# Weight loads issued as ring slots come free, and the LayerNorm's affine part as two VectorE operations

### What is the reference?

```python
proj = jnp.einsum("bsd,de->bse", x, w_in[l])              # D = 2048
q, k, v, gate_b, gate_c, h = jnp.split(proj, split_pts, axis=-1)
q = rope(q, positions); k = rope(k, positions)            # 16 and 2 heads of 64
attn = sliding_window_gqa(q, k, v, attn_sinks[l])         # window 128
conv = gate_b * causal_depthwise_conv(gate_c * h, short_conv_w[l])
mix = jnp.concatenate([attn, conv], axis=-1)
x = layer_norm(DEEPNORM_ALPHA * x + mix @ w_out[l], ln1_g[l], ln1_b[l])
u = causal_depthwise_conv(x @ ffn_w_up[l], ffn_conv_w[l]) # 2 x 5632 columns
a, g = jnp.split(u, 2, axis=-1)
y = (jax.nn.silu(a) * g) @ ffn_w_down[l]
x = layer_norm(DEEPNORM_ALPHA * x + y, ln2_g[l], ln2_b[l])
# layer_norm(x, g, b): (x - mean) * rsqrt(var + 1e-5) * g + b, in float32
```

### What does the change do?

The order of all weight loads is written down in advance as `plan`. A load is no longer issued where its weights are first used: whenever a user of weights has been put into the queues (`ring_release`), all loads of the plan whose slots have then been released are put into GpSimd's queue. The order of the loads and the number of slots stay.

In the LayerNorm, the normalisation on ScalarE, the product with `ln_g` on VectorE, the sum with `ln_b` on GpSimd and the small product of mean and 1/deviation are replaced by two `scalar_tensor_tensor` on VectorE: (z - mean) * g, and then times 1/deviation plus b.

```diff
--- before.py
+++ after.py
@@ -282,17 +282,54 @@
             bank_ctr[0] += 1
             return b
 
-        ring_cur = [0]
-
-        def ring_load(src_ap, nhs, shape):
-            if nhs == 2 and ring_cur[0] % 2 == 1:
-                ring_cur[0] += 1
-            slot = ring_cur[0] % NHS
-            ring_cur[0] += nhs
-            keys = ["ring%d" % (slot + i) for i in range(nhs)]
-            v = ringview(slot, shape)
-            P.dma("pool", "s_ring%d" % slot, v, src_ap, reads=(), writes=keys)
-            return v, keys
+        plan = []
+        for u_ in range(NU):
+            for j in range(5 + 2 * ACH + 3 * CCH):
+                plan.append((("win", j), win_d[j], 1, [KC, 128]))
+            for n_ in range(ND):
+                plan.append((("wout", n_), wout_d[n_], 2, [KC, NW]))
+            for q_ in range(FQ):
+                for cq_ in range(CQ):
+                    plan.append((("wup", q_ * CQ + cq_, 0), wup_d[q_ * CQ + cq_, 0], 1, [KC, 128]))
+                    plan.append((("wup", q_ * CQ + cq_, 1), wup_d[q_ * CQ + cq_, 1], 1, [KC, 128]))
+                for n_ in range(ND):
+                    plan.append((("wdn", q_, n_), wdn_d[q_, n_], 2, [CQ, NW]))
+        ring = {"ni": 0, "ng": 0, "cur": 0, "owner": [None] * NHS, "done": set(), "info": {}}
+
+        def ring_try_issue():
+            while ring["ni"] < len(plan):
+                j = ring["ni"]
+                _tag, src, nhs, shape = plan[j]
+                cur_ = ring["cur"]
+                if nhs == 2 and cur_ % 2 == 1:
+                    cur_ += 1
+                slot = cur_ % NHS
+                owners = [ring["owner"][slot + i] for i in range(nhs)]
+                if any(o is not None and o not in ring["done"] for o in owners):
+                    break
+                keys = ["ring%d" % (slot + i) for i in range(nhs)]
+                v = ringview(slot, shape)
+                P.dma("pool", "s_ring%d" % slot, v, src, reads=(), writes=keys)
+                for i in range(nhs):
+                    ring["owner"][slot + i] = j
+                ring["info"][j] = (v, keys)
+                ring["cur"] = cur_ + nhs
+                ring["ni"] += 1
+
+        def ring_get(tag):
+            j = ring["ng"]
+            if j >= ring["ni"]:
+                ring_try_issue()
+            assert j < ring["ni"], "ring stalled"
+            assert plan[j][0] == tag, ("weight plan mismatch", plan[j][0], tag)
+            ring["ng"] += 1
+            v, keys = ring["info"][j]
+            return v, keys, j
+
+        def ring_release(*js):
+            for j in js:
+                ring["done"].add(j)
+            ring_try_issue()
 
         def mm_group(outap, pairs, reads, writes):
             def fn(e, outap=outap, pairs=pairs):
@@ -331,15 +368,12 @@
                                                                        op0=ALU.add), reads=[kmv], writes=[ksd])
             P.op("act", lambda e, lnsd=lnsd: e.activation(out=lnsd, in_=lnsd, func=AF.Sqrt), reads=[ksd], writes=[ksd])
             P.op("dve", lambda e, lnrs=lnrs, lnsd=lnsd: e.reciprocal(out=lnrs, in_=lnsd), reads=[ksd], writes=[krs])
-            P.op("dve", lambda e, lnnm=lnnm, lnmv=lnmv, lnrs=lnrs: e.scalar_tensor_tensor(
-                out=lnnm, in0=lnmv[:, 0:1], scalar=-1.0, in1=lnrs, op0=ALU.mult, op1=ALU.mult),
-                reads=[kmv, krs], writes=[knm])
-            P.op("act", lambda e, lnnm=lnnm, lnrs=lnrs: e.activation(out=zrow, in_=zrow, func=AF.Identity, bias=lnnm, scale=lnrs),
-                 reads=[zkey, krs, knm], writes=[zkey])
-            P.op("dve", lambda e: e.tensor_tensor(out=zrow, in0=zrow, in1=ln_g, op=ALU.mult),
-                 reads=[zkey, "lnp"], writes=[zkey])
-            P.op("pool", lambda e: e.tensor_tensor(out=zrow, in0=zrow, in1=ln_b, op=ALU.add),
-                 reads=[zkey, "lnp"], writes=[zkey])
+            P.op("dve", lambda e, lnmv=lnmv: e.scalar_tensor_tensor(out=zrow, in0=zrow, scalar=lnmv[:, 0:1], in1=ln_g,
+                                                                    op0=ALU.subtract, op1=ALU.mult),
+                 reads=[zkey, kmv, "lnp"], writes=[zkey])
+            P.op("dve", lambda e, lnrs=lnrs: e.scalar_tensor_tensor(out=zrow, in0=zrow, scalar=lnrs, in1=ln_b,
+                                                                    op0=ALU.mult, op1=ALU.add),
+                 reads=[zkey, krs, "lnp"], writes=[zkey])
             if want_bf16:
                 xb = ln_xb2[sl]
@@ -372,8 +406,8 @@
             rope_ctr = [0]
 
             def rope_chunk(j0, dst, dkey, lo):
-                wa, ka = ring_load(win_d[j0], 1, [KC, 128])
-                wb, kb = ring_load(win_d[j0 + 1], 1, [KC, 128])
+                wa, ka, ja_ = ring_get(("win", j0))
+                wb, kb, jb_ = ring_get(("win", j0 + 1))
                 for (t0, n) in tiles(lo, TX, TILE):
                     b1, b2 = nb(), nb()
                     proj_group(wa, ka, t0, n, b1)
@@ -389,10 +423,11 @@
                     dd = dst[:, t0 - lo:t0 - lo + n]
                     P.op("pool", lambda e, dd=dd, n=n, r0=r0, r1=r1: e.tensor_tensor(out=dd, in0=r0[:, 0:n], in1=r1[:, 0:n], op=ALU.add),
                          reads=["rs%d" % si, "rs%d" % (si + 1)], writes=[dkey])
+                ring_release(ja_, jb_)
             for kv in range(2):
                 rope_chunk(2 * kv, krot[:, kv, :], "krot%d" % kv, 0)
-            wv, kvk = ring_load(win_d[4], 1, [KC, 128])
+            wv, kvk, jv_ = ring_get(("win", 4))
...
-                wC, kC = ring_load(win_d[j0], 1, [KC, 128])
-                wH, kH = ring_load(win_d[j0 + 1], 1, [KC, 128])
-                wB, kB_ = ring_load(win_d[j0 + 2], 1, [KC, 128])
+                wC, kC, jC_ = ring_get(("win", j0))
+                wH, kH, jH_ = ring_get(("win", j0 + 1))
+                wB, kB_, jB_ = ring_get(("win", j0 + 2))
...
```

More of the change, by code:

```diff
@@ L412, in build_program @@
                     reads=["ps%d" % b], writes=["vaug"])
+            ring_release(jv_)
             for j in range(ACH):
@@ L428, in build_program @@
                          reads=["ps%d" % b2, "cs"], writes=["chbuf"])
+                ring_release(jC_, jH_)
                 w0, w1, w2 = (scw[:, 3 * cc_ + k:3 * cc_ + k + 1] for k in range(3))
@@ L443, in build_program @@
                         op=ALU.mult), reads=["ps%d" % b, "cacc"], writes=["mix%d" % (ACH + cc_)])
+                ring_release(jB_)
             pt_ctr = [0]
@@ L535, in build_program @@
             for n_ in range(ND):
-                wo, wok = ring_load(wout_d[n_], 2, [KC, NW])
+                wo, wok, jo_ = ring_get(("wout", n_))
                 for i in range(NB + 1):
@@ L544, in build_program @@
                          reads=["ps%d" % b, "z%d" % i], writes=["z%d" % i])
+                ring_release(jo_)
             P.handoff(K_MIX, K_LN)
@@ L580, in build_program @@
                     ch = q * CQ + cq
-                    wa, wak = ring_load(wup_d[ch, 0], 1, [KC, 128])
-                    wg, wgk = ring_load(wup_d[ch, 1], 1, [KC, 128])
+                    wa, wak, jwa_ = ring_get(("wup", ch, 0))
+                    wg, wgk, jwg_ = ring_get(("wup", ch, 1))
                     us = ch % 2
@@ L596, in build_program @@
                              reads=["ps%d" % b2], writes=["ub%d1" % us])
+                    ring_release(jwa_, jwg_)
                     for (ub_, ac, ag_, uk, ak) in ((ua, acc_a, 0, "ub%d0" % us, "acca"), (ug, acc_g, 1, "ub%d1" % us, "accg")):
@@ L611, in build_program @@
                 for n_ in range(ND):
-                    wd, wdk = ring_load(wdn_d[q, n_], 2, [CQ, NW])
+                    wd, wdk, jd_ = ring_get(("wdn", q, n_))
                     for i in range(NB):
@@ L625, in build_program @@
                                  reads=["ps%d" % b, zk], writes=[zk])
+                    ring_release(jd_)
             if u + 1 < NU:
```

### What did one profiled run look like?

The page is one execution under the profiler, slowest core; times in us unless marked ns, Lnnn a source line. Parts: engine busy times, 40 slices in busy tenths (PEclk is TensorE's granted clock), DMA queues, the critical chain, the costliest instruction groups (busy, mean ns, idle before and its releaser), DMA issues.

```text
span 3898.4 us, 58869 instructions; the slowest of 8 cores (3866.9 to 3898.4 us)
## 1 busy us (share of the span) xinstructions
PE 3117.1 (80%) x22800; PEld 2137.3 (55%) x22800; DVE 1448.5 (37%) x2284; ACT 610.8 (16%) x959; POOL 413.4 (11%) x463
## 2 busy tenths in 40 slices
PE   2778988915999999999347799886189999999990
PEld 1434545803676676767323345476156867768670
DVE  0111243233534445354521123423345354453545
ACT  0000032033202112021100000410322020220202
POOL 1111000022000000000221100000310000000003
PEclk9889976957999999999678899588589999999995
DMA  5225323204344353443532253041053443435322
GB/s 94 39 44 87 55 44 109 42 13 73 64 76 77 59 88 66 81 76 56 135 84 37 39 98 65 13 131 33 0 96 54 86 72 65 86 59 88 70 46 108
DMA packets 60171, 263.76 MB, mean 68 GB/s; under 512 B 7296, under 2 KB 7680, under 8 KB 52480
## 3 DMA queue, kind: packets, MB, share of 16 engines
q0 software_dynamic: 52560, 213.18, 31.3%
q1 hardware_dynamic: 7344, 46.82, 3.3%
HBM read 456.35 MB, written 16.78 MB: 121 GB/s over the span
## 4 chain that ended last, share of the span: by engine, by line
PE 77%; DMA 7%; DVE 6%; ACT 3%; issue 3%; POOL 3%; SPq 0%; DVEq 0%; POOLq 0%; ACTq 0%
PE ps L302 71%; DMA arena<-w_in 3%; DVE arena L339 2%; POOL arena L341 2%; PE ps L465 2%; ACT arena L337 2%; DMA arena<-xtm 1%; DMA arena<-xT 1%; DVE arena L326 1%; DMA arena<-ln 1%; PE ps L457 1%; ACT arena L345 1%; DVE arena L503 1%; PE ps L458 1%; POOL arena L390 1%
## 5 line engine op out<-in xcount | busy, mean ns | idle before, releaser
L302 PE MATMUL ps<-arena 128*128 128x256 bf16 (+4 forms) x20608 | 2865.0, 302 | 364.3 <-DMA arena<-w_in 194.8
L302 PEld LDWEIGHTS ps<-arena 128*128 128x128 bf16 x20608 | 1973.7, 98 | 1255.0 <-issue 426.2
L600 DVE TENSOR_SCALAR arena<-arena 128x1024 f32<-128x1024 f32 x176 | 133.8, 760 | 573.1 <-ACT arena L593 573.1
L624 DVE TENSOR_TENSOR arena<-arena,ps 128x256 f32<-128x256 f32 x384 | 161.8, 421 | 317.1 <-PE ps L302 317.1
L593 ACT ACTIVATE arena<-ps 128x342 f32<-128x342 f32 x264 | 119.3, 452 | 858.5 <-PE ps L302 858.5
L561 PE MATMUL ps<-arena 128*128 128x128 bf16 x288 | 33.6, 309 | 262.4 <-ACT arena L345 262.4
L602 DVE SCALAR_TENSOR_TENSOR arena<-arena 128x1024 f32<-128x1024 f32 x176 | 226.1, 1285 | 19.1 <-DVE arena L600 0.9
L605 DVE SCALAR_TENSOR_TENSOR arena<-arena 128x1024 f32<-128x1024 f32 x176 | 226.0, 1284 | 18.8 <-DVE arena L602 0.5
L341 POOL TENSOR_TENSOR arena<-arena 128x2048 f32<-128x2048 f32 x34 | 152.9, 4498 | 446.9 <-DVE arena L339 446.9
L110 POOL DMA_DIRECT2D arena<-w_up x176 | 93.8, 537 | 939.1 <-PE ps L302 939.1
L595 ACT ACTIVATE arena<-ps 128x342 f32<-128x342 f32 x264 | 120.8, 458 | 439.7 <-PE ps L302 439.7
(11 more groups left out here) (52 smaller groups left out, 1150.2 us busy)
## 6 DMA issues: line engine op xcount, KB each, us to landing
arena<-w_up POOLq DMA_DIRECT2D x176, 512.0 KB, 5.9
arena<-w_in POOLq DMA_DIRECT2D x90, 512.0 KB, 7.1
arena<-w_down POOLq DMA_DIRECT2D x64, 704.0 KB, 6.6
arena<-xtm SPq DMA_DIRECT2D x18, 1024.0 KB, 16.4
arena<-w_out POOLq DMA_DIRECT2D x16, 1024.0 KB, 8.7
out<-arena SPq DMA_DIRECT2D x16, 1024.0 KB, 3.9
arena<-xT POOLq DMA_DIRECT2D x16, 640.0 KB, 6.3
arena<-ln SPq DMA_DIRECT2D x8, 1024.0 KB, 5.0
```

Of the source, the lines that this page charges most:

```text
L302: ins = e.matmul(outap, l, r, start=(i == 0), stop=(i == n - 1))
L600: P.op("dve", lambda e, ub_=ub_, ac=ac, w2=w2: e.tensor_scalar(out=ac, in0=ub_[:, 2:2 + T], scalar1=w2, scalar2=None, op0=ALU.mult), reads ...
L624: P.op("dve", lambda e, zs=zs, b=b: e.tensor_tensor(out=zs, in0=zs, in1=ps[:, b, 0:NW], op=ALU.add), reads=["ps%d" % b, zk], writes=[zk])
```

### What were the times without the change?

| what | us |
|---|---|
| the two timed runs | 3892.4 and 4195.88, median 4044.14 |
| the profiled execution, its time | 3899.98 |
| its span on the slowest core | 3898.4 |
| spans of the 8 cores | 3866.9 to 3898.4 |
| TensorE matmuls busy | 3117.1 (80%) |
| VectorE busy | 1448.5 (37%) |
| ScalarE busy | 610.8 (16%) |
| GpSimd busy | 413.4 (11%) |

### Did it help?

The edit saved 7.3% of the run time.

The kernel with the change takes 3611.52 us as the median of all its runs, the kernel before 3983.02 us; both medians mix in runs in which a part of the chip ran slower, and the comparison leaves those out. The ratio is 0.9271 (95% interval 0.926 to 0.9283): 284 us less, faster. The profiled execution has a span of 3609.2 us on its slowest core (3593.2 to 3609.2 over the cores), at a mean granted TensorE clock (as a share of full speed) of 0.906 against 0.878 before.

A forecast was written before the change was run, and what follows sets the result against it. TensorE was taken to set the end (77% of the chain of waits); 144 rotary + 25 boundary + 76 first LayerNorm + 8 = 253 us off 3892, about 3640 us. Predicted 3645 us, range 3590 to 3740, faster 0.95.

The forecast's parts named there:

- Rotary waits: Rotary projections of both units: weight loads behind GpSimd's rotary adds run three to four chunks ahead, 144 us of TensorE waits vanish.
- LayerNorm: First LayerNorm, nine blocks in each unit: affine part 8.9 to 5.1 us, some 4.2 us less a block, 76 us.
- The earlier w_up: Earlier w_up weights, counted together with the last block's tail: some 8 us more.
- the end of the last LayerNorm: The last block's tail, counted together with earlier w_up weights: some 8 us more.
- The second LayerNorm: Second LayerNorm of a unit: bound by VectorE, keeps its pace.
- Boundary of the units: Idle stretch of 95.3 us between the two units: about 25 us given back, not 95.
- the input block queued behind the early weights: Boundary of the units: unit 1's first weights land during the down-projection, but its input block is queued behind them.
- the second LayerNorm that holds up the first results: Boundary: eight PSUM banks can't be drained until the second LayerNorm has left VectorE and its rows are stored.
- The way to the other side: Late input block and eight early loads delay restart and start; with LayerNorm on VectorE, all eaten up, about 3900 us; slower 0.02.

### Why was the prediction right, and where its sizes were off?

The change makes the kernel 284 us faster (ratio 0.9271), and the forecast, 3645 us out of a sum of 253 us, was right in the direction and, within 1%, in the time. The main cause is that TensorE no longer waits for weights in the rotary projections. Those stages became 91.2 and 95.8 us shorter in the two units, 187 us of the 289 us between the two profiled spans. The first LayerNorm gave 38.7 and 40.1 us, the boundary of the units 16.5, the last LayerNorm 7.2. With the early loads alone the kernel took 173 us less than before (179 by the medians), with the new LayerNorm alone 107 us less.

**Rotary waits: the mechanism was right, the size too small.** The forecast said that the loads stood in GpSimd's queue behind the rotary adds, that TensorE waited 144 us for them (194.8 us without the first load's 67.9, and 17.2 ahead of V), and that all of it would go. It did: after, the only wait for these weights is the 68.9 us at the start. But the stages gained 187 us, 43 more than the waits. The term left out, put at nothing without a reason, is what each wait did to the matmuls behind it: the granted clock fell from 1.00 to 0.50 within the wait and was at 0.50 in the first 2 us after one, then 0.73 and 1.00, so that a query chunk of 15.8 us took 17.1 to 18.7. With the waits of the kernel before filled by useless matmuls and the loads left where they were, the chunk took 15.76 us at a clock of 1.00, and the kernel was 41 us faster (33 to 48): 2 us for each of 20 waits. In its trace 37 of the 45 us less are the real matmuls and 8 are waits that became shorter. So the clock is shown for 37 of the missing 43 us, and the other 6 stay open. The trace of before would have told it: TensorE's busy share counts the slow matmuls as work, while the granted clock of the rotary stretches of unit 0 stood at 0.85 to 0.89.

**LayerNorm: right in total, partly by luck, as errors cancel.** The forecast took 2.5 us for each new VectorE operation on 2048 columns, scaled from 1.285 us on 1024, and so 4.2 us less for a block. They measured 2.335 and 2.351 us, since a part of the 1.285 us is fixed, and a block comes every 10.67 instead of 15.46 us, 4.8 less. But only the 16 blocks that follow another gain this, 77 us in all, and the first block of each unit came 3.1 and 1.0 us later: the two loads of the LayerNorm's parameters, which lead the stage, took 7.5 and 7.7 us instead of 4.9 each in unit 0, while two loads of w_up now run beside them. The earlier w_up (5.8 us of waits gone) and the end of the last LayerNorm (7.2 us) gave 13 us where 8 were forecast. The second LayerNorm did not keep its pace, as the forecast had it: at the boundary a block comes every 8.9 us instead of 9.25. In sum 86 us were measured for a forecast of 84.

**Boundary of the units: 25 us forecast, 16.5 found.** The 25 us were an estimate without a sum behind it. Two limits were named, the input block queued behind the early weights and the second LayerNorm that holds up the first results. Both are there and lie close together. The input block's eight loads are issued one after another from 1.6 us after the last matmul of unit 0 on, and TensorE restarts 78.7 us after it; the first result leaves PSUM at 98 us (105 before). With the input block put ahead of the weights, TensorE restarted after 33.1 us but then stood 34.4 us with all banks full, and only 8 us were gained. So in the kernel after it is the input block that TensorE waits for, and the drain of the first results (behind the second LayerNorm, the last store and the loads of the rotary tables) is the next limit, 8 us further on. The boundary gain also did not belong to the early loads alone: with the new LayerNorm alone TensorE restarted after 26.8 us, because the adds of the LayerNorm were out of GpSimd's queue, and then waited 62.7 us; with the early loads alone it stood 67.0 and again 31.6 us, because those adds now waited behind the input block: 98.6 us in all, 3 more than the one wait of 95.3 before.

**The way to the other side.** The forecast named early loads that crowd the DMA engines and a delayed input block as the way to lose everything. The delay of the input block is real, but the restart was still 16.5 us earlier than before, and with eight early loads at the start the first matmul of the program came only 1.0 us later.

### What carries over to other kernels?

When a wait of TensorE is taken away, count also what it does to the matmuls behind it: read the granted clock in a few stretches of 2 us after one wait, and add the difference for every wait; here it was 2 us on top of 7. A queue that does both arithmetic and loads makes each hostage of the other, so look at what stands ahead of a load, and, when loads are moved forward, at what then stands behind them. Before pulling a load across a boundary, find the moment at which the first results can leave PSUM; a restart earlier than eight banks of matmuls ahead of it (27 us here) is worth nothing more.

### What did the runs show of the hardware?

Adding work made the kernel faster: 20 times 28 matmuls of 512 columns with no use, and 41 us less. In the traces 37 of 45 us are real matmuls that ran faster, with the clock at 1.00. The rows of a rotary chunk show two levels, 0.50 late in a wait of 6.8 us and right after it, and 1.00 in steady work; 0.73 is the mean of a stretch in which the clock changes (1.00 at 224 to 226, 0.50 at 228 to 231). The Trainium skill says the same in "TensorE: Matmul & The Clock Gate", Part 1: idle, the array runs at half rate (1.2 GHz), busy at the full 2.4 GHz. This trace agrees, with 5 matmuls of 512 columns in 2 us at 0.50 and 11 at 1.00.

On VectorE, (a op scalar) op b in float32 takes 1.285 us on 1024 and 2.335 us on 2048 columns, 1.05 us for 1024 columns more and so an estimated 0.23 us that don't depend on the size; a plain product of two tensors takes 2.292 us on 2048 columns. The second arithmetic step of the fused form is nearly free: 0.04 us. The Trainium skill's page "VectorE: DVE Perf Modes", section on the TRN2 errata, has (N + 151)/0.96 ns for an addition of two float32 tensors, 2291 ns at 2048, and the product in the trace of before agrees (2.292 us).
